# Twelve weight panels loaded early in the macaron block, u projected with its tokens as the stationary side, and three gate panels ahead of keys(1)

## The chip, the cores and the metric

One Trainium2 chip, all 8 cores, float32 data throughout. Each core runs the same program on its own roll of the 512 tokens and keeps 64 of them as its own. The metric is the device time in microseconds of the slowest core. No core talks to another.

## What is computed

A block of three parts on x (512 tokens, width 1024): FFN1 (width 2816), a token mixer, FFN2, each with a modulation that comes from c through a matrix `w_ada`, a residual and a layer norm. Cut to what matters here:

```python
h = x * (1.0 + mod(0, 1)) + mod(0, 0)
x = layer_norm(ALPHA * x + 0.5 * mod(0, 2) * swiglu(h, ffn1_w_in[l], ffn1_w_out[l]), ...)
h = x * (1.0 + mod(1, 1)) + mod(1, 0)
z = h @ w_mix_in          # u (512), q (512), six k/v parts (128 each), 24 head gates, two branch gates (1024 each)
y_a = pool_mixer(u) @ w_branch_a
y_b = nsa_attention(q, k..., v..., g_nsa, ...) @ w_branch_b
y = (g_a * y_a + g_b * y_b) @ w_mix_out
x = layer_norm(ALPHA * x + mod(1, 2) * y, ...)
h = x * (1.0 + mod(2, 1)) + mod(2, 0)
x = layer_norm(ALPHA * x + 0.5 * mod(2, 2) * swiglu(h, ffn2_w_in[l], ffn2_w_out[l]), ...)
```

`pool_mixer` takes running means of u over 2 to 16 tokens, so a core needs u for its 64 own tokens and for the 16 before them (the halo).

## The kernel before, in words

FFN1 and the keys and values are computed on every core for all 512 tokens; all that follows (u, q, gates, attention output, mixing, FFN2) is computed for the 64 own tokens only.

**Weights split in two.** FFN1 and the k/v weights come in panels of 128 x 1024 through two buffers `raw`. ScalarE rounds each to `w_hi` (L1117), GpSimd makes `w_lo` (L611), TensorE multiplies three ways (L645 to L647). Beside this, 256 KB pieces of `w_ada` come into `ada_raw` and VectorE adds them up (L1567). SyncE issues all of it in one order: a raw panel, then its pieces of `w_ada` (`ada_units`).

**The ring.** From the mixer on, weights are used once, straight from a ring of 32 slots of 512 KB: 111 panels in the order of use. Panels 0 to 7 are u and q, then 16 branch gate panels with the small `pool_w` (256 KB) among them as number 13, then branch_a 4 (25 to 28), branch_b 4, mix_out 8, and FFN2 in two kinds (384 or 512 KB). `ring_panel` (L506) waits until the slot's last user is done (`ring_used`), then issues on SyncE's queue. Slots lie in memory that other stages leave: 8 where `h_hi` was (H1), 2 in the FFN1 activations (ACT), 4 in X, 6 in `raw`, `w_hi` and `w_lo` (W), 8 where `k_hi` was (H2), 4 in the rest of `w_hi`, `w_lo` (V).

**What holds the ring back.** Panels 0 to 7 go out during the second product of FFN1, one after each raw panel 14 to 21 of its 24 (`RING_EARLY`, L183, L551). Then SyncE's order is: the k/v panels, the weights `w1k` and `w1v` of the compressor (2 MB each), panels 8 and 9, panels 10 to 17 as `own_inputs` gives its slots free, panels 18 to 21 once X is free, panel 22 once `keys(1)` is done (`panels_used`, L582), and panel 28 once `values` is done (L586). From there on a panel i waits only for panel i - 32.

**TensorE's order** around the change (L888 to L893): `first_ffn()`, `keys(0)` (keys of the last 256 tokens), `own_inputs()` (L776: for each of 8 k, u as four products with 128 weight columns stationary and 80 tokens moving, L783; q as two products with the 64 own tokens stationary, L786), `keys(1)`, `values()`, then the compressor (L918), the head gates (L928) and attention, between whose steps `branch_gates` (L903) puts gate panels: 3, 1 and 1 at three places (`GATES_AT`), 11 in the loop over the last units. `project` (L751) does a panel as two products of 512 columns (L755, L756), one on either half of the result's partitions.

**The norm ahead of the keys.** `norm_halves` on VectorE (L1519) and ScalarE (L1212) works on half of the tokens at a time: VectorE normalizes tile m of X (L1503, L1505), ScalarE scales it into `hh` (L1229) and rounds that to `k_hi` (L1232), GpSimd or VectorE makes `k_lo` (L616, L1516), and `keys` waits for each `k_lo`. VectorE then makes `h_own`, the 80 tokens of `own_inputs`, from X (L1542, L1544), and after the second half `x_own` (L1712, L1714).

Of the kernel before, what the change touches and what calls it, by code (L numbers as in the profile page):

```python
# [21 lines left out]
F32 = mybir.dt.float32  # L22
# [100 lines left out]
GATES_EARLY = 5  # L123
GATES_AT = (0, 3, 4, GATES_EARLY)
# [9 lines left out]
for _kind, _part in FFN2_ORDER:  # L134
# [3 lines left out]
    else:  # L138
# [8 lines left out]
GATE_BANK = (7, 1)  # L147
# [32 lines left out]
           + [o + 4096 * i for o in (O_RAW, O_WHI + 2 * 4096, O_WLO + 2 * 4096) for i in range(2)]  # L180
           + [O_H2 + 4096 * i for i in range(SLOTS_H2)] + [o + 4096 * i for o in (O_WHI, O_WLO) for i in range(2)])

RING_EARLY = {14 + i: i for i in range(SLOTS_H1)}  # L183


RING_LAP = ([SLOTS_H1 + i for i in range(SLOTS_ACT)] + list(range(SLOTS_H1))
            + list(range(SLOTS_H1 + SLOTS_ACT, RING)))


def ring_slot(i):  # L190

    return i if i < SLOTS_H1 else RING_LAP[(i - SLOTS_H1) % RING]


def freed_by(i):

    return max((j for j in range(max(i - RING, 0), i) if ring_slot(j) == ring_slot(i)), default=-1)


def landed_count(i):  # L200

    last = min(i - i % 2 + 1, N_RING - 1)
    return 16 * sum(ring_slot(j) // 2 == ring_slot(i) // 2 for j in range(last + 1))
# [36 lines left out]
def over_tokens(cols, n):  # L240

    return cols.rearrange("p (m o) -> p m o", o=1).broadcast_to([P, KT, n])


def build(nc, xT, cols, ada_w, ada1, ffn1_in, ffn1_out, kv_w, w1, w2, pos, ident_in,
          core_in, dist_in, ln_rows_in, mix_w, gate_w, pool_w, branch_a, branch_b, mixout_w, ffn2_in, ffn2_out, out):
    with ExitStack() as ctx:
# [18 lines left out]
        hh = at("hh", [P, KT, T], O_ADARAW)  # L266
# [13 lines left out]
        ring = [at(f"ring{i}", [P, 1024], RING_AT[i]) for i in range(RING)]  # L280
# [8 lines left out]
        o_part = at("o_part", [P, N_PAIRS, HEAD], B + 10240)  # L289
        pads = at("pads", [P, 4, OWN + HALO], B + 14336)  # L290
# [200 lines left out]
        def _(sp):  # L491
# [14 lines left out]
            def ring_panel(i):  # L506
                src, width = stream[i]
                need(sp, ring_used, freed_by(i) + 1)
                sp.dma_start(ring[ring_slot(i)][:, 0:width], src).then_inc(ring_landed[ring_slot(i) // 2], 16)
# [36 lines left out]
            for i in range(OUT_PANELS):  # L546
# [4 lines left out]
                if i in RING_EARLY:  # L551

                    sp.wait_ge(panels_used, IN_PANELS)
                    ring_panel(RING_EARLY[i])

# [16 lines left out]
            for i in range(SLOTS_H1, N_RING):  # L572
                if i == 2 * SLOTS_H1 + SLOTS_ACT:

                    sp.wait_ge(own_made, 2)
                    sp.wait_ge(h_hi_done, 3 * KT)
                if i == 2 * SLOTS_H1 + SLOTS_ACT + SLOTS_X:

                    sp.wait_ge(h_low_pool, N_LOW_POOL)
                    sp.dma_start(dist[:, :], dist_in[:, :]).then_inc(dist_landed, 16)  # L580

                    sp.wait_ge(panels_used, B_KV + GROUP)  # L582
                    sp.wait_ge(split_done, N_PANELS)
                if i == 2 * SLOTS_H1 + SLOTS_ACT + SLOTS_X + SLOTS_W:
# [13 lines left out]
        def _(gp):  # L598
# [15 lines left out]
            def low(h, m):  # L614
                gp.wait_ge(h_hi_done, KT * (h + 1) + m + 1)
                gp.tensor_tensor(k_lo[:, m, tokens_of(h)], hh[:, m, tokens_of(h)], k_hi[:, m, tokens_of(h)].bitcast(F32),  # L616
# [24 lines left out]
        def _(pe):  # L641
# [105 lines left out]
            def landed(i):  # L747

                pe.wait_ge(ring_landed[ring_slot(i) // 2], landed_count(i))
# [26 lines left out]
            def own_inputs():  # L776

                pe.wait_ge(own_made, 1)
                for k in range(KT):
                    w = landed(R_UQ + k)  # L780
                    for g in range(4):
                        to = (HALO + OWN) * g
                        pe.matmul(psum[:, U_BANK, to:to + HALO + OWN], w[:, g * P:(g + 1) * P], h_own[:, k, :],  # L783
                                  start=(k == 0 and g == 0), stop=(k == KT - 1 and g == 3))
# [3 lines left out]
                    ins.then_inc(ring_used, 1)  # L788

            def values():  # L790
# [100 lines left out]
            own_inputs()  # L891
            keys(1)
            values()  # L893


# [1134 lines left out]
```

## Time and profile before

| | us |
|---|---|
| median of 3 runs (597.57 to 598.56) | 598.15 |
| time of the profiled execution | 600.77 |
| its span on the slowest core (core 4) | 598.9 |
| spans of the 8 cores | 594.9 to 598.9 |
| TensorE busy, of the span | 572.9 (96%) |
| VectorE, ScalarE, GpSimd busy | 302.1, 178.2, 203.8 |
| DMA: moved, mean rate | 140.19 MB, 234 GB/s |

The page cuts the span into 40 slices of 15 us. Two of its lines matter: the share of the 16 DMA engines, and what they moved.

```profile
PE   6999999999999999999999999999999999999763
...
DMA  8993767868556566565666778639999999999992
GB/s 217 333 323 101 205 185 219 252 222 215 158 199 210 170 186 207 192 180 178 201 201 201 191 211 237 164 79 285 307 314 325 332 314 327 330 328 323 326 328 87
```

Each digit is a share in tenths, 9 for 90% or more; the GB/s stand slice by slice.

### The profile page before, as it was taken

The numbers are of one execution on the slowest core, as the hardware profiler recorded it, in microseconds if no ns is written. First come the engines' busy times: TensorE is split into PE (matmuls) and PEld (weight loads), VectorE is DVE, ScalarE is ACT, GpSimd is POOL, SyncE is SP. The second block draws the span as 40 slices with busy tenths as digits, with TensorE's granted clock in tenths as the row PEclk, the third lists the DMA queues.
The fourth block names the chain that finished last, engine by engine and source line by source line (L and its number), as shares of the span: only waits on it lengthen the run. The fifth ranks groups of instructions, "written<-read, shape, count | busy, mean of one in ns | idle before, by whom it ended". The sixth has DMA issues, their size and how long they took to land.

```text
span 598.9 us, 7781 instructions; the slowest of 8 cores (594.9 to 598.9 us)
## 1 busy us (share of the span) xinstructions
PE 572.9 (96%) x3098; PEld 421.4 (70%) x3098; DVE 302.1 (50%) x486; ACT 178.2 (30%) x266; POOL 203.8 (34%) x104
## 2 busy tenths in 40 slices
PE   6999999999999999999999999999999999999763
PEld 3777887887887887887887887899896653533211
DVE  3454597885565665665388574159341621320002
ACT  3444734323323322323222122337212422200010
POOL 0332356454444444444444554546324000000000
PEclk9799999999999999999999999999999999999998
DMA  8993767868556566565666778639999999999992
GB/s 217 333 323 101 205 185 219 252 222 215 158 199 210 170 186 207 192 180 178 201 201 201 191 211 237 164 79 285 307 314 325 332 314 327 330 328 323 326 328 87
DMA packets 49907, 140.19 MB, mean 234 GB/s; under 512 B 5328, under 2 KB 10320, under 8 KB 48464
## 3 DMA queue, kind: packets, MB, share of 16 engines
q1 hardware_dynamic: 49728, 139.63, 75.7%
q8 instruction: 24, 0.39, 0.3%
q10 hardware_dynamic: 144, 0.08, 0.1%
q14 instruction: 11, 0.09, 0.1%
HBM read 139.42 MB, written 0.26 MB: 233 GB/s over the span
## 4 chain that ended last, share of the span: by engine, by line
PE 89%; DMA 8%; DVE 1%; SPq 1%; POOL 1%; ACT 0%; issue 0%; DVEq 0%; ACTq 0%
PE psum L645 22%; PE psum L646 21%; PE psum L647 21%; PE psum L755 11%; DMA ring<-in_ffn_out 3%; DMA ring<-in_ffn_in 2%; DMA ada_first<-in_ada 2%; PE psum L684 1%; PE psum L967 1%; PE psum L783 1%; PE psum L918 1%; PE psum L899 1%; PE psum L786 1%; PE psum L663 1%; PE psum L801 1%; PE psum L800 1%
## 5 line engine op out<-in xcount | busy, mean ns | idle before, releaser
L611 POOL TENSOR_TENSOR w_lo<-raw,w_hi 128x1024 fp32r<-128x1024 f32 x74 | 185.6, 2511 | 233.9 <-ACT w_hi L1117 233.7
L1567 DVE SCALAR_TENSOR_TENSOR acc<-ada_raw,cact,acc 128x512 f32<-128x512 f32 x98 | 125.5, 1316 | 32.3 <-DMA ada_raw<-in_ada_w 32.2
L645 PE MATMUL psum<-h_hi,w_hi 128*128 128x512 f32 x352 | 138.7, 394 | 0.0
L646 PE MATMUL psum<-h_lo,w_hi 128*128 128x512 f32 x352 | 137.2, 390 | 0.0
L647 PE MATMUL psum<-h_hi,w_lo 128*128 128x512 f32 x352 | 137.1, 389 | 0.0
L1117 ACT ACTIVATE w_hi<-raw 128x1024 fp32r<-128x1024 f32 x74 | 77.8, 1052 | 65.6 <-DMA raw<-in_ffn_out 34.4
L645 PEld LDWEIGHTS psum<-h_hi,w_hi 128*128 128x128 f32 x352 | 66.1, 188 | 17.9 <-issue 4.1
L647 PEld LDWEIGHTS psum<-h_hi,w_lo 128*128 128x128 f32 x352 | 66.1, 188 | 13.9
L646 PEld LDWEIGHTS psum<-h_lo,w_hi 128*128 128x128 f32 x352 | 66.1, 188 | 13.3
L645 PE MATMUL psum<-act_hi,w_hi 128*128 128x512 f32 (+1 forms) x198 | 73.0, 368 | 0.0
L647 PE MATMUL psum<-act_hi,w_lo 128*128 128x512 f32 (+1 forms) x198 | 72.4, 366 | 0.0
L646 PE MATMUL psum<-act_lo,w_hi 128*128 128x512 f32 (+1 forms) x198 | 72.4, 365 | 0.0
L755 PE MATMUL psum<-ring,h 128*64 128x512 f32 (+1 forms) x96 | 39.7, 561 | 4.4 <-DMA ring<-in_ffn_in 2.9
L645 PEld LDWEIGHTS psum<-act_hi,w_hi 128*128 128x128 f32 x198 | 37.3, 189 | 7.2 <-issue 1.2
L646 PEld LDWEIGHTS psum<-act_lo,w_hi 128*128 128x128 f32 x198 | 37.4, 189 | 6.0
L647 PEld LDWEIGHTS psum<-act_hi,w_lo 128*128 128x128 f32 x198 | 37.3, 189 | 6.0
L756 PE MATMUL psum<-ring,h 128*64 128x512 f32 (+1 forms) x96 | 39.7, 561 | 0.0
L1181 ACT ACTIVATE act_hi<-scr 128x512 fp32r<-128x512 f32 x21 | 13.3, 633 | 87.8 <-DVE scr L1589 87.8
L1584 DVE SCALAR_TENSOR_TENSOR scr<-scr,psum 128x512 f32<-128x512 f32 x22 | 15.0, 684 | 47.2 <-ACT scr L1187 47.2
L755 PEld LDWEIGHTS psum<-ring,h 128*64 128x64 f32 x96 | 12.4, 137 | 29.3 <-issue 20.9
L755 PE MATMUL psum<-ring,actT 128*64 128x512 f32 x44 | 20.7, 600 | 7.1 <-DMA ring<-in_ffn_out 7.1
L1187 ACT ACTIVATE scr<-psum 128x512 f32<-128x512 f32 x22 | 13.0, 593 | 43.4 <-PE psum L647 43.4
(295 smaller groups left out, 697.0 us busy)
## 6 DMA issues: line engine op xcount, KB each, us to landing
ada_raw<-in_ada_w SPq DMA_DIRECT2D x112, 256.0 KB, 5.3
raw<-in_ffn_in SPq DMA_DIRECT2D x44, 512.0 KB, 4.3
ring<-in_ffn_in SPq DMA_DIRECT2D x32, 512.0 KB, 13.5
ring<-in_mix_w SPq DMA_DIRECT2D x24, 512.0 KB, 11.9
ring<-in_ffn_out SPq DMA_DIRECT2D x22, 512.0 KB, 17.8
ada_first<-in_ada SPq DMA_DIRECT2D x8, 1024.0 KB, 14.8
raw<-in_ffn_out SPq DMA_DIRECT2D x16, 448.0 KB, 4.2
ring<-in_ffn_in SPq DMA_DIRECT2D x16, 384.0 KB, 15.9
```

The source lines that it names most:

```text
L611: gp.tensor_tensor(w_lo[:, p % 4, :], raw[:, p % 2, :], w_hi[:, p % 4, :].bitcast(F32), ALU.subtract).then_inc(split_done, 1)
L645: pe.matmul(o_, w_hi[:, wslot, ws], xh, start=first, stop=False)
L646: pe.matmul(o_, w_hi[:, wslot, ws], xl, start=False, stop=False)
L647: return pe.matmul(o_, w_lo[:, wslot, ws], xh, start=False, stop=last)
L663: ins = pe.matmul(psum[32 * q:32 * q + 32, 6, 0:2 * P], one_col[:, first:first + 32], acc[:, n % ADA_SLOTS, 2 * P * q:2 * P * q + 2 * P], ...
L755: pe.matmul(psum[0:OWN, b, 0:half], tokens, w[:, col:col + half], start=first, stop=last)
L756: return pe.matmul(psum[OWN:2 * OWN, b, 0:half], tokens, w[:, col + half:col + width], start=first, stop=last)
L1117: act.activation(w_hi[:, p % 4, :], raw[:, p % 2, :], ACT.Copy).then_inc(split_hi, 1)
L1181: act.activation(act_hi[:, c - 1, :], scr[:, (c - 1) % 2, :], ACT.Copy).then_inc(act_hi_done, 1)
L1187: act.activation(scr[:, c % 2, :], bank(b), ACT.Tanh, scale=0.5).then_inc(tanh_done, 1)
L1567: dve.scalar_tensor_tensor(a, ada_raw[:, b, :], sc, a, ALU.mult, ALU.add).then_inc(ada_used, 1)
L1584: dve.scalar_tensor_tensor(scr[:, c % 2, :], scr[:, c % 2, :], 1.0, bank(b), ALU.add, ALU.mult).then_inc(gated, 1)
```

## The change

1. The ring's first twelve panels are early ones, not eight. Panels 0 to 3 get four new slots in the memory of `ada_raw` and its sums (free once the modulation is summed); they are issued after raw panels 20 to 23 of FFN1's second product, and wait for the last use of that memory. Panels 4 to 11 take the eight H1 slots and are issued after raw panels 12 to 19. The new slots are used once.
2. `hh`, which lay there, is gone: ScalarE scales X in place. Since X is then overwritten, `x_own` is made by ScalarE ahead of it, in eight activations of 64 columns (`keep_own`), and `h_own` is copied by VectorE.
3. `own_inputs` projects u with the own tokens stationary and the weights moving: two products of 256 columns for the 64 own tokens, and four of 128 columns on 32 stationary columns for the halo. The result has tokens in its partitions, so VectorE copies it to `u_rows` and TensorE turns it back with three transposes in `values`.
4. `GATES_AT` becomes (3, 6, 7, 8): three gate panels go between `own_inputs` and `keys(1)`. They are summed in bank 5, and bank 7 takes over the turns that bank 5 had. `pool_w` becomes panel 16. The loop over the last units keeps 8 gate panels instead of 11.
5. SyncE's waits follow: panel 18 now waits for the low parts too, the wait for the k/v splits moves to the `raw` slots (panel 26), and ScalarE splits one panel more ahead of each square in FFN1's second product.

```diff
-GATES_EARLY = 5
-GATES_AT = (0, 3, 4, GATES_EARLY)
+GATES_EARLY = KT
+GATES_AT = (3, 6, 7, GATES_EARLY)
...
-GATE_BANK = (7, 1)
+GATE_BANK = (5, 1)
+TURN_BANK = (4, 7)
...
-RING_EARLY = {14 + i: i for i in range(SLOTS_H1)}
...
+SLOTS_ADA = 4
+EARLY = SLOTS_ADA + SLOTS_H1
+RING_EARLY = {12 + i: SLOTS_ADA + i for i in range(SLOTS_H1)} | {OUT_PANELS - SLOTS_ADA + i: i for i in range(SLOTS_ADA)}
+RING_LAP = ([SLOTS_H1 + i for i in range(SLOTS_ACT)] + list(range(KT - SLOTS_ADA))
+            + list(range(SLOTS_H1 + SLOTS_ACT, RING)) + list(range(KT - SLOTS_ADA, SLOTS_H1)))
...
@@ own_inputs
-                    for g in range(4):
-                        to = (HALO + OWN) * g
-                        pe.matmul(psum[:, U_BANK, to:to + HALO + OWN], w[:, g * P:(g + 1) * P], h_own[:, k, :],
-                                  start=(k == 0 and g == 0), stop=(k == KT - 1 and g == 3))
+                    for i in range(2):
+                        pe.matmul(psum[OWN * i:OWN * i + OWN, U_BANK, 0:2 * P], h_own[:, k, HALO:],
+                                  w[:, 2 * P * i:2 * P * i + 2 * P], start=(k == 0), stop=False)
+                    for g in range(4):
+                        pe.matmul(psum[32 * g:32 * g + 32, U_BANK, 2 * P:3 * P], h_own[:, k, 0:32],
+                                  w[:, g * P:(g + 1) * P], start=False, stop=(k == KT - 1))
@@ values, at t == 2
                         pe.wait_ge(q_twice_made, 1)
+                        turn_rows(U_BANK, u_rows[:, :])
@@ TensorE's order
             own_inputs()
+            branch_gates(0, GATES_AT[0])
             keys(1)
@@ norm_halves on ScalarE
+                def keep_own(m):
+
+                    act.activation(x_own[:, m % 4, m // 4, :], X[:, m, OWN0:T], ACT.Identity,
+                                   bias=mod[:, 3, m:m + 1], scale=mod[:, 2, m:m + 1]).then_inc(x_scaled, 1)
...
                     act.wait_ge(xhat_done, KT * (h + 1) + m + 1)
-                    to = psum[:, LOW_BANK, 0:HALF] if m in LOW_DVE[h] else hh[:, m, tokens_of(h)]
+                    if h == 0:
+                        keep_own(m)
+                        act.wait_ge(x_scaled, KT + m + 1)
+                    to = psum[:, LOW_BANK, 0:HALF] if m in LOW_DVE[h] else X[:, m, tokens_of(h)]
@@ norm_halves on VectorE
-                link(dve.tensor_tensor(h_own[:, :, :], X[:, :, OWN0 - HALO:T], over_tokens(mod[:, 0, :], HALO + OWN),
-                                       ALU.mult))
-                dve.tensor_tensor(h_own[:, :, :], h_own[:, :, :], over_tokens(mod[:, 1, :], HALO + OWN),
-                                  ALU.add).then_inc(own_made, 1)
+                dve.tensor_copy(h_own[:, 1:5, :], X[:, 1:5, OWN0 - HALO:T])
+                dve.wait_ge(h_made, 2 * (KT - 1))
+                dve.tensor_copy(h_own[:, 6:8, :], X[:, 6:8, OWN0 - HALO:T]).then_inc(own_made, 1)
@@ after norm_halves on VectorE
-            link(dve.tensor_tensor(own, X[:, :, OWN0:T].rearrange("p (h c) t -> p h c t", h=2), by_tile(mod[:, 2, :]),
-                                   ALU.mult))
-            dve.tensor_tensor(own, own, by_tile(mod[:, 3, :]), ALU.add).then_inc(own_made, 1)
...
+            dve.tensor_copy(u_rows[:, :], psum[:, U_BANK, 0:3 * P])
```

**SyncE's queue**, from the end of FFN1's second product to the end of `values`. Before (ring0 to ring7 are the H1 slots, ring8 and ring9 ACT, ring10 to ring13 X, ring14 to ring19 W, from ring20 on H2):

```order
L509 DMA ring8_87<-in_mix_w 128x1024
L509 DMA ring9_88<-in_mix_w 128x1024
L509 DMA ring0_79<-in_mix_w 128x1024 [waits ring_used]
L509 DMA ring7_86<-in_mix_w 128x1024 [waits ring_used]
L509 DMA ring10_89<-in_mix_w 128x1024 [waits h_hi_done,own_made]
L509 DMA ring13_92<-in_mix_w 128x1024
L580 DMA dist_136<-in_dist 128x512 [waits h_low_pool]
L509 DMA ring14_93<-in_mix_w 128x1024 [waits split_done,panels_used]
L509 DMA ring19_98<-in_branch_a 128x1024
L509 DMA ring20_99<-in_branch_a 128x1024 [waits panels_used]
```

Now, first at the end of FFN1's second product (ring32 to ring35 are the new slots):

```order
L514 DMA ring7_85<-in_mix_w 128x1024 [waits panels_used]
L500 DMA raw_54<-in_ffn1_out 128x896 [waits split_done]
L514 DMA ring32_110<-in_mix_w 128x1024 [waits ada_cols,ada_used,panels_used]
L500 DMA raw_54<-in_ffn1_out 128x1024 [waits split_done]
L514 DMA ring35_113<-in_mix_w 128x1024 [waits ada_cols,ada_used,panels_used]
```

Twelve ring panels are issued between raw panels here, eight before; the last four wait for the sums of `w_ada` too. Then SyncE's queue in the stretch that answers to the one before:

```order
L514 DMA ring8_86<-in_mix_w 128x1024
L514 DMA ring9_87<-in_mix_w 128x1024
L514 DMA ring0_78<-in_mix_w 128x1024 [waits ring_used]
L514 DMA ring3_81<-in_mix_w 128x1024 [waits ring_used]
L514 DMA ring10_88<-in_mix_w 128x1024 [waits h_low_pool,h_hi_done,own_made]
L514 DMA ring13_91<-in_mix_w 128x1024
L591 DMA dist_140<-in_dist 128x512 [waits ring_used]
L514 DMA ring14_92<-in_mix_w 128x1024 [waits panels_used]
L514 DMA ring17_95<-in_branch_a 128x1024
L514 DMA ring18_96<-in_branch_a 128x1024 [waits split_done]
L514 DMA ring19_97<-in_branch_a 128x1024
L514 DMA ring20_98<-in_branch_a 128x1024 [waits panels_used]
```

Four panels have gone ahead of the k/v panels; only four, not eight, are left that wait for `own_inputs`; the waits ahead of ring14 and ring20 stand where they stood, with the same six panels between them.

**TensorE**, from `own_inputs` to the start of `keys(1)` (the first and the last k). Before:

```order
L783 MATMUL psum<-h_own_127,ring0_79 128x80 [waits ring_landed0,own_made]
L783 MATMUL psum<-h_own_127,ring0_79 128x80 x3
L786 MATMUL psum<-ring0_79,h_own_127 64x256 x2
L783 MATMUL psum<-h_own_127,ring7_86 128x80 [waits ring_landed3]
L783 MATMUL psum<-h_own_127,ring7_86 128x80 x3
L786 MATMUL psum<-ring7_86,h_own_127 64x256 x2
L645 MATMUL psum<-k_hi_52,w_hi_55 128x256 [waits h_low_dve]
```

Now:

```order
L795 MATMUL psum<-ring32_110,h_own_131 64x256 [waits ring_landed14,own_made]
L795 MATMUL psum<-ring32_110,h_own_131 64x256
L798 MATMUL psum<-ring32_110,h_own_131 32x128 x4
L801 MATMUL psum<-ring32_110,h_own_131 64x256 x2
L795 MATMUL psum<-ring3_81,h_own_131 64x256 [waits ring_landed1]
L795 MATMUL psum<-ring3_81,h_own_131 64x256
L798 MATMUL psum<-ring3_81,h_own_131 32x128 x4
L801 MATMUL psum<-ring3_81,h_own_131 64x256 x2
L768 MATMUL psum<-ring4_82,h_own_131 64x512 [waits ring_landed2,xhat_done]
L769 MATMUL psum<-ring4_82,h_own_131 64x512
L768 MATMUL psum<-ring5_83,h_own_131 64x512 [waits ring_landed2]
L658 MATMUL psum<-k_hi_52,w_hi_55 128x256 [waits h_low_dve]
```

Each k has three shapes of stationary side in turn (64, 32, 64 columns) instead of two (128, 64), and six products of gate panels stand ahead of `keys(1)`.

## Rows read from the trace of the kernel before

**Rows 1.** Stretches: us, busy us (instructions) by engine, clock, DMA share, GB/s.
```profile
core 4: us, PE busy (x) PEld busy (x) DVE busy (x) ACT busy (x) POOL busy (x), PEclk, DMA share, GB/s
329.90:333.30 3.40, 3.40 (x17) 2.81 (x16) 3.40 (x2) 1.06 (x1) 3.40 (x2) 1.00 0.00 0
401.20:402.40 1.20, 1.20 (x12) 1.20 (x11) 1.13 (x4) 0.69 (x3) 1.10 (x2) 1.00 0.00 0
402.40:404.40 2.00, 1.91 (x14) 1.50 (x13) 1.97 (x6) 1.87 (x5) 2.00 (x2) 1.00 0.82 234
440.00:451.80 11.80, 11.80 (x100) 11.67 (x101) 6.75 (x16) 1.70 (x4) 1.60 (x2) 1.00 1.01 312
451.80:588.90 137.10, 124.84 (x740) 55.17 (x742) 28.64 (x92) 28.15 (x57) 4.64 (x4) 1.00 0.99 322
```

**Rows 2.** The chain of waits, last 50 us: start us, us, what.
```profile
...
551.08 14.86 DMA ring<-in_ffn_in
...
568.36 19.56 DMA ring<-in_ffn_out
...
596.10 0.40 DVEq L247
```

**Rows 3.** SyncE's waits, 400 to 460 us: total us, times, longest us.
```profile
SPq L509 <- PE psum L786: 12.6, 8, 3.6
SPq L509 <- PE psum L805: 7.3, 1, 7.3
```

**Rows 4.** SyncE's DMA issues, in order of time: start us, us, queue, line.
```profile
401.27 0.92 SPq L561 DMA_DIRECT2D raw<-in_kv_w  x2
...
412.21 1.36 SPq L509 DMA_DIRECT2D ring<-in_mix_w  x2
...
440.26 0.33 SPq L509 DMA_DIRECT2D ring<-in_mix_w  x1
...
451.78 0.33 SPq L509 DMA_DIRECT2D ring<-in_branch_a  x1
```

**Rows 5.** TensorE in `own_inputs`, in order of time; one k of eight.
```profile
417.04 1.12 PE L783 MATMUL psum<-h_own,ring 128*128 128x80 f32 x8
418.08 0.65 PE L786 MATMUL psum<-ring,h_own 128*64 128x256 f32 x4
418.67 1.12 PE L783 MATMUL psum<-h_own,ring 128*128 128x80 f32 x8
```

**Rows 6.** The chain of waits, 470 to 496 us: TensorE after 128-column work.
```profile
472.36 0.45 PE psum L899 x4
...
493.10 0.57 PE psum L755
493.68 0.42 PE psum L755
...
494.11 0.42 PE psum L755
```

**Rows 7.** TensorE in order of time: 32-column products early in the kernel.
```profile
29.09 1.07 PE L684 MATMUL psum<-ada_first,cpad 128*32 128x256 f32 x16
```

**Rows 8.** ScalarE in `keys(0)`, in order of time: idle before, and what ended it.
```profile
402.26 0.60 ACT L1229 ACTIVATE hh<-X,mod 128x256 f32<-128x256 f32 x1 [0.51 <-DVE X L1505]
...
404.95 0.60 ACT L1229 ACTIVATE hh<-X,mod 128x256 f32<-128x256 f32 x1 [0.25 <-DVE X L1505]
...
410.89 0.60 ACT L1229 ACTIVATE hh<-X,mod 128x256 f32<-128x256 f32 x1 [0.81 <-DVE X L1505]
```

**Rows 9.** GpSimd at the last low part that `keys(0)` waits for.
```profile
412.02 1.37 POOL L616 TENSOR_TENSOR k_lo<-hh,k_hi 128x256 fp32r<-128x256 f32 x1 [0.77 <-ACT k_hi L1232]
```

**Rows 10.** ScalarE, one line: ns min/median/max of a 64-wide activation.
```profile
L1356 ACT ACTIVATE h<-psum,mod x4: 395/402/409, 518.0 to 518.8; 128x64 f32<-128x64 f32 x4
```

**Rows 11.** VectorE and ScalarE in the second product of FFN1.
```profile
347.11 0.74 DVE L1614 SCALAR_TENSOR_TENSOR X<-psum,mod,X 128x512 f32<-128x512 f32 x1
...
347.89 0.63 ACT L1210 ACTIVATE scr<-X 128x512 f32<-128x512 f32 x1 [10.46 <-DVE X L1614]
```

More of the change, by code:

```diff
@@ L277, in build @@
         first_b = at("first_b", [P, 8], R + 89600)
-        ring = [at(f"ring{i}", [P, 1024], RING_AT[i]) for i in range(RING)]
+        ring = [at(f"ring{i}", [P, 1024], RING_AT[i]) for i in range(len(RING_AT))]
         B = O_RING + 4096 * SLOTS_ACT
@@ L289, in build @@
         o_part = at("o_part", [P, N_PAIRS, HEAD], B + 10240)
+        u_rows = at("u_rows", [P, 3 * P], O_SCR)
         pads = at("pads", [P, 4, OWN + HALO], B + 14336)
@@ L508, in ring_panel @@
                 need(sp, ring_used, freed_by(i) + 1)
-                sp.dma_start(ring[ring_slot(i)][:, 0:width], src).then_inc(ring_landed[ring_slot(i) // 2], 16)
+                sp.dma_start(ring[ring_slot(i)][:, 0:width], src).then_inc(ring_landed[landed_sem(i)], 16)
             def rows(w, k, col=0, width=1024):
@@ L553, in _ @@
                     sp.wait_ge(panels_used, IN_PANELS)
+                    if RING_EARLY[i] < SLOTS_ADA:
+                        sp.wait_ge(ada_used, len(ADA_UNITS))
+                        sp.wait_ge(ada_cols, sums_count(N_ADA - 1))
                     ring_panel(RING_EARLY[i])
@@ L788, in own_inputs, with turn_rows, branch_gates @@
                     ins.then_inc(ring_used, 1)
+            def turn_rows(b, src):
+                for c in range(src.shape[1] // P):
+                    ins = pe.transpose(psum[:, b, c * P:(c + 1) * P], src[:, c * P:(c + 1) * P], ident[:, :])
+                return ins
+            def branch_gates(first, end):
+                for i in range(first, end):
+                    q, k = divmod(i, KT)
+                    if k == 0:
+                        if q == 0:
+                            pe.wait_ge(xhat_done, 3 * KT)
+                        else:
+                            pe.wait_ge(pooled_made, 1)
+                    project(R_GATES[i], h_own[:, k, HALO:], GATE_BANK[q], k == 0, k == KT - 1).then_inc(ring_used, 1)
             def values():
@@ L891, in _ @@
             own_inputs()
+            branch_gates(0, GATES_AT[0])
             keys(1)
             values()
-            def turn_rows(b, src):
-                for c in range(src.shape[1] // P):
-                    ins = pe.transpose(psum[:, b, c * P:(c + 1) * P], src[:, c * P:(c + 1) * P], ident[:, :])
-                return ins
-            def branch_gates(first, end):
-                for i in range(first, end):
-                    q, k = divmod(i, KT)
-                    if k == 0:
-                        pe.wait_ge((pads_made, pooled_made)[q], 1)
-                    project(R_GATES[i], h_own[:, k, HALO:], GATE_BANK[q], k == 0, k == KT - 1).then_inc(ring_used, 1)
             pe.wait_ge(w1_landed, 32)
@@ L1515, in low @@
                 src = psum[:, SUM_BANK if k == 0 and h == 0 else LOW_BANK, 0:HALF]
+                if h == 0 and k > 0:
+                    dve.tensor_copy(h_own[:, k, :], src[:, HALF - OWN - HALO:])
                 dve.tensor_tensor(k_lo[:, k, tokens_of(h)], src, k_hi[:, k, tokens_of(h)].bitcast(F32),
@@ L1530, in norm_halves @@
                 late_tile(1)
+                dve.tensor_copy(h_own[:, 0, :], psum[:, SUM_BANK, HALF - OWN - HALO:HALF])
                 late_sum(1)
```

66 lines of the change are left out of this document (34 added, 32 removed).

## The prediction

> **What bounds the kernel now.** I began with the page's slices: the DMA share is 9 from slice 28 to the last but one, so from about 410 us to 589 us the queue never rests, while before that it is at 5 to 7 tenths. Then the chain of waits: its last 50 us hang on two long DMA pieces, 14.86 us and 19.56 us [rows 2]; TensorE, at 96% of the span, is idle for 137.10 - 124.84 = 12.3 us of the stretch after 451.8 us [rows 1]. So the stream of ring panels sets the end, and TensorE has some 12 us to spare. Third, SyncE's waits: 12.6 us in eight waits for `own_inputs` (L786), 7.3 us in one for the last product of `values` (L805) [rows 3]. That queue waits and the DMA engines still run, because they have a backlog. The question is how large it is at the two places where panels 22 and 28 are let go, 440.26 and 451.78 us [rows 4].
>
> **The backlog, in bytes.** From panel 28 on there are still owed 67 panels of 0.524 MB, 16 of 0.393 MB and 1.05 MB for `ln_rows`: 42.47 MB. From 451.8 us to 588.9 us the engines moved 137.10 x 322 = 44.15 MB [rows 1], so 1.68 MB lay before panel 28, 5.2 us, and its data began near 457.0 us. Likewise from 440.0 us 3.68 + 44.15 = 47.83 MB were moved [rows 1] against 45.62 MB owed from panel 22 on: a backlog of 2.21 MB, 7.1 us at 312 GB/s.
>
> **The change, part by part.**
>
> *Four panels earlier.* They leave the full stretch and are moved in FFN1's second product: 2.10 MB, at 312 GB/s 6.7 us of credit. But panel 22 still waits for the end of `keys(1)` and panel 28 for the end of `values`, and the same panels stand ahead of each. The backlog of 2.21 MB at 440 us shrinks to 0.11 MB, so the engines run dry at about 440.4 us. The credit then is what is left after two dry spells, and their length hangs on when TensorE ends `keys(1)` and `values`.
>
> *own_inputs.* One k takes 418.67 - 417.04 = 1.63 us: 1.04 for u, 0.59 for q [rows 5], eight of them 13.0 us. The q products show what 64 stationary columns cost with 256 moving: a panel's pass of 512 columns takes 0.43 us next to its like and 0.57 us after 128-column work [rows 6], so a change of shape costs about 0.15 us, and the q pair is 0.43 + 0.15. The new k is 0.43 for u (it follows q in the same shape), 0.15 + 0.21 for the halo (four products of 128 columns side by side, half of a 256-column pair), 0.15 + 0.43 for q: 1.37 us. Eight times 0.26 is 2.1 us less. Bounds: 1.07 us if no change of shape costs anything (4.5 us less), 1.5 us if the halo products overlap less (1.0 us less). I take 1.37, as both changes are like the one that the rows price.
>
> Here a rule of the Trainium skill speaks against the change: TensorEngine Tiling (Array Packing), Key Properties, says that a change of tiling mode drains TensorE, and the new order changes it twice in each k. By that rule the k is the 1.37 us above and the total 596.4; without it the k is 1.07 us and the total 594.0. The 0.57 beside 0.42 in [rows 6] agrees with the rule.
>
> *Three gate panels ahead of keys(1).* Two passes of 0.43 us each [rows 6]: 3 x 0.86 = 2.6 us ahead of `keys(1)`, taken out of the later loop. In the loop they cost nothing before and give nothing back now, since TensorE is not the bound there; ahead of `keys(1)` they delay both releases of the ring.
>
> *Three transposes in values.* Four take 0.45 us [rows 6], three 0.34 us, ahead of the release of panel 28 alone.
>
> *ScalarE's eight extra activations.* A 64-wide one takes 0.40 us to its end [rows 10], and the next waits for it: 8 x 0.42 = 3.4 us in a chain that now idles 0.51, 0.25 and 0.81 us for VectorE [rows 8]. So tile 7 is 1.8 us late. Its low part ends at 413.39 us [rows 9], and TensorE takes it at 414.07 us (`own_inputs` begins at 415.51 us, less twelve products of 0.12), which hides 0.7 us. VectorE's low part of tile 5 waits for ScalarE and stands ahead of the statistics and tile 7, which puts back some 0.4 us. I take 1.5 us of delay; bounds 0 (only the 0.3 us from start to start count) and 2.7 us (none of the idle time absorbs any).
>
> *Edits at no cost.* VectorE's copies of `h_own` are shorter than the two passes they replace; `x_own` leaves VectorE where nothing waited for it; its new copy `u_rows` falls in its idle time behind `own_inputs`; the turn of q waits for `pads`, which VectorE makes two steps earlier. The first gate of the second group now comes right behind `pool_w`'s products and waits some 0.5 us for `pooled`; that, and a loop with less filler, is covered by TensorE's 12.3 idle us. If that cover were gone, each would count in full.
>
> *Sum.* `keys(1)` ends at 440.26 + 1.5 - 2.1 + 2.6 = 442.3 us. Data follow an issue by about 1.15 us: issued at 401.27 [rows 4], nothing moved until 402.40 [rows 1]. First dry spell 440.4 to 443.4 us: 3.0 us. Six panels, 3.15 MB at 312 GB/s, take 10.1 us, to 453.5. `values` ends at 451.78 + 1.5 - 2.1 + 2.6 + 0.3 = 454.1 us, data flow from 455.3: second dry spell 1.8 us. Panel 28's data begin at 455.3 instead of 457.0 us, and from there 42.47 MB run as before: **1.7 us less**. The span goes from 598.9 to 597.2 us; the profiled execution took 600.77 us, the median of the shown runs is 2.6 us below that, at 598.15, and so goes to 596.4 us.
>
> By the skill's DMA: Bandwidth & Descriptors, Anatomy of one DMA, the fixed cost of a DMA is about 2.0 us; were that the lag after each dry spell in place of 1.15, the total would be 597.3. [Rows 1, 4] show 1.15 us to the first data.
>
> **Rivals.**
>
> *A, the narrow products do not overlap* (slower). If the four halo products run one after the other, they take 0.85 us a k instead of 0.21, and the k is 2.01 us: 5.1 us later at both releases. Panel 28's data begin at 460.4 us, 3.4 us later than before: 601.5 us. It decides slower from a k of about 1.75 us on. Against it: sixteen 32-column rows of 256 columns took 1.07 us [rows 7], a quarter of a one-by-one run. For it: those rows have twice the columns to hide the loads behind.
>
> *B, the credit is eaten* (no change). ScalarE's chain costs its 2.7 us and the halo 0.1 us a k more: panel 28's data begin at 457.3 us, 598.4 us. For it: VectorE, ScalarE and GpSimd are all nearly full in `keys(0)`, and [rows 9] show GpSimd at 1.37 us for one low part.
>
> *C, shapes change for free* (faster): the k is 1.07 us, 4.1 us back, 594.0 us.
>
> *D, the queue never runs dry*, since my bytes are off: the full 6.7 us, 591.5 us. The two rates differ by 3% only, so I give it little.
>
> *E, the early loads hurt FFN1*. Panels are issued from raw panel 12 on, beside `w_ada`. Already now VectorE finishes a tile late there (347.11 us) and ScalarE idles 10.46 us for it [rows 11]. Two more panels are 3.3 us of transfer, but 3.4 us without any just ahead of it (329.9 to 333.3 us [rows 1]) take them up, and ScalarE now splits one panel earlier. If a stall of 2 us came all the same: 598.4 us.
>
> **How the numbers follow.** A measurement of this kernel tells 0.2%, 1.2 us, from no change. Forecast (596.4 us, own range 594.6 to 598.2) 0.55: most of it faster, some within 0.2%. C 0.13, D 0.05, B 0.14, A 0.07, E 0.06. Faster is 0.42 of the forecast with C and D: 0.60. Same is 0.13 of the forecast, 0.10 of B and 0.03 of E: 0.26. Slower is the rest: 0.14. The range takes in C and B with the unknown costs around them: 593.2 to 599.2 us; it leaves out D and A.
>
> **What would show it.** In the profile after: slices or windows with a DMA share below 0.9 between 438 and 444 us and between 452 and 456 us; the last ring data some 1.7 us earlier; SyncE's wait ahead of panel 28 no shorter than now; a k of `own_inputs` at 1.37 us from start to start; `own_inputs` beginning 1.5 us later; twelve ring panels landed before the k/v panels. I am wrong if the DMA share stays at 1.0 through both releases (D), if a k takes over 1.75 us (A), or if TensorE idles before 400 us (E).

## The result, and the profile after

| | kernel before | changed kernel |
|---|---|---|
| median of 12 runs, us | 598.54 | 600.12 |
| lowest to highest | 597.57 to 599.83 | 599.46 to 602.71 |
| profiled execution: time, span | 600.77, 598.9 (core 4) | 601.61, 599.7 (core 6) |

The ratio is 1.0028 [1.0019, 1.0037]: **slower by some 1.6 us**, where I had forecast 1.7 us faster. Ratios, here and below, are taken from the executions in which no die ran at a lower clock; the medians beside them are of all executions.

The plan of TensorE came out as worked out. TensorE in `own_inputs` of the changed kernel, in order of time, answers to [rows 5]:

```profile
419.07 0.60 PE L795 MATMUL psum<-ring,h_own 128*64 128x256 f32 x4
419.60 0.43 PE L798 MATMUL psum<-ring,h_own 128*32 128x128 f32 x8
419.96 0.65 PE L801 MATMUL psum<-ring,h_own 128*64 128x256 f32 x4
420.44 0.60 PE L795 MATMUL psum<-ring,h_own 128*64 128x256 f32 x4
```

One k is 420.44 - 419.07 = 1.37 us, where it was 1.63. Its parts are less exact than their sum: from start to start 0.53, 0.36 and 0.48 us, where 0.43, 0.36 and 0.58 had been added up. By the Trainium skill's TensorEngine Tiling (Array Packing), Key Properties, a change of tiling mode drains the engine; the trace agrees, with 1.37 us against the 1.07 worked out for changes that cost nothing.

The stretches of the changed kernel's core 6 around the two releases (start and end us, length, busy time of each engine, granted clock, share of the DMA engines, GB/s) answer to [rows 1]:

```profile
440.00:442.00 2.00, 2.00 (x19) 2.00 (x19) 0.00 (x0) 0.00 (x0) 0.99 (x1) 1.00 0.27 104
442.00:445.10 3.10, 3.10 (x28) 3.10 (x27) 1.79 (x5) 1.09 (x2) 2.47 (x2) 1.00 0.03 3
445.10:454.50 9.40, 9.40 (x81) 9.40 (x80) 4.96 (x12) 0.60 (x1) 3.46 (x3) 1.00 0.95 326
456.40:457.10 0.70, 0.70 (x10) 0.44 (x7) 0.00 (x0) 0.00 (x0) 0.00 (x0) 1.00 0.00 0
457.10:589.90 132.80, 120.79 (x710) 52.95 (x708) 28.62 (x92) 27.57 (x56) 0.31 (x1) 1.00 0.97 321
```

and SyncE's issues of panels 22 and 28 there, to [rows 4]:

```profile
443.15 0.33 SPq L514 DMA_DIRECT2D ring<-in_mix_w  x1
...
454.98 0.33 SPq L514 DMA_DIRECT2D ring<-in_branch_a  x1
```

On this core the queue does run dry twice, ahead of panel 22's data (until 445.1 us) and of panel 28's (until 457.1). The last line checks the bytes: with nothing left before panel 28, 132.80 x 321 = 42.63 MB were moved against the 42.47 owed. But these data begin at 457.1 us, where [rows 1] put them at 457.0 and the forecast at 455.3. An issue into the empty queue brought its first data after 445.1 - 443.15 = 1.9 us and 457.1 - 454.98 = 2.1 us, not after the 1.15 us of [rows 1, 4]. That is no fixed cost of an issue, though. On core 7, whose queue restarts 3.2 us before that of core 6, the two issues, and the stretches behind the first of them, are

```profile
439.99 0.33 SPq L514 DMA_DIRECT2D ring<-in_mix_w  x1
451.82 0.33 SPq L514 DMA_DIRECT2D ring<-in_branch_a  x1
```

```profile
440.00:440.90 0.90, 0.90 (x10) 0.90 (x9) 0.82 (x2) 0.90 (x2) 0.82 (x2) 1.00 0.00 0
440.90:443.70 2.80, 2.80 (x26) 2.80 (x25) 2.63 (x8) 0.18 (x1) 2.72 (x3) 1.00 0.98 296
```

so the data follow after 0.9 us, and after the second issue as well. It is so in each of the pairs 0 and 1, 2 and 3, 4 and 5, 6 and 7: behind panel 22 the first data take 0.9 us on the core that restarts first, and 1.9 to 2.1 us on the other, whose partner is streaming by then. Panel 22 lands 3.6 to 3.8 us behind its issue on the four first cores and 5.2 to 5.7 us on the four others. Behind panel 28 it is the same, 0.9 to 1.0 us on the first four; of the others cores 2 and 6 run dry as well, cores 0 and 5 do not. The slowest core is one that comes second.

The Trainium skill's DMA: Bandwidth & Descriptors, Anatomy of one DMA, puts the fixed cost of a DMA issued by GpSimd near 2.0 us, most of it between the last byte and the semaphore; no run here measures that split. These DMAs are SyncE's, and 0.9 to 2.1 us is the time to their first data, so this is another quantity than the prediction's sentence took it for.

SyncE's waits between 400 and 460 us on that core answer to [rows 3]:

```profile
SPq L514 <- PE psum L801: 13.1, 4, 10.1
SPq L514 <- PE psum L660: 11.2, 1, 11.2
...
SPq L514 <- PE psum L838: 7.9, 1, 7.9
```

The wait for `values` (L838) has 7.9 us where it had 7.3; the one for `keys(1)` (L660) has 11.2 us. On this core both are now waits that the DMA engines feel. The chain still ends on two long DMA pieces, as in [rows 2]:

```profile
552.64 15.57 DMA ring<-in_ffn_in
...
570.63 17.96 DMA ring<-in_ffn_out
```

**The slowest core is not the mean core.** The spans of some of its cores, with the mean granted clock:

```profile
core 0: 597.9 us, clock 0.993
core 1: 594.7 us, clock 0.996
core 2: 598.0 us, clock 0.990
...
core 4: 593.9 us, clock 0.995
...
core 6: 599.7 us, clock 0.990
```

Cores 2 and 6 are the latest (core 0 next to 2), and they are the two on which TensorE waited in FFN1's second product for VectorE's sums of `w_ada`; on core 6 (what waited for what: us, times, longest):

```profile
PE psum L768 <- DMA ring<-in_ffn_out: 6.8, 7, 1.3
PE psum L768 <- DMA ring<-in_ffn_in: 3.7, 5, 1.2
...
PE psum L676 <- DVE acc L1596: 1.2, 1, 1.2
```

The profile of the kernel before has the same stall, 1.3 us, on its core 3, so the change did not bring it; the kernel e11 below, with the loads of the kernel before, has it on two cores, with 1.4 and 2.9 us. And the mean over the eight cores of the end of that product is 401.00 us, against 401.04 before.

### The profile page after: what moved, and what is told of

The parts are those of the page before. It is cut to its first block, busy times and chain, and to the rows that moved or that the text cites. A ratio compares the mean times of both kernels' runs of the same rounds, so it can differ in the third digit from the quotient of the medians.

```text
span 599.7 us, 7863 instructions; the slowest of 8 cores (593.8 to 599.7 us)
## 1 busy us (share of the span) xinstructions
PE 572.1 (95%) x3133; PEld 417.5 (70%) x3133; DVE 291.5 (49%) x487; ACT 181.6 (30%) x274; POOL 201.1 (34%) x104
## 4 chain that ended last, share of the span: by engine, by line
PE 79%; DMA 10%; DVE 4%; ACT 2%; issue 2%; POOL 1%; SPq 1%; DVEq 0%; ACTq 0%
PE psum L658 19%; PE psum L659 18%; PE psum L660 18%; PE psum L768 11%; DMA ring<-in_ffn_out 3%; DMA ring<-in_ffn_in 3%; DMA ada_raw<-in_ada_w 3%; DMA ada_first<-in_ada 2%; PE psum L985 1%; PE psum L697 1%; DVE acc L1596 1%; PE psum L935 1%; PE psum L808 1%; POOL w_lo L624 1%; PE psum L801 1%
## 5 line engine op out<-in xcount | busy, mean ns | idle before, releaser
L660 PE MATMUL psum<-h_hi,w_lo 128*128 128x512 f32 x352 | 137.1, 389 | 0.0
L1596 DVE SCALAR_TENSOR_TENSOR acc<-ada_raw,cact,acc 128x512 f32<-128x512 f32 x98 | 110.5, 1162 | 34.4 <-DMA ada_raw<-in_ada_w 34.1
L660 PEld LDWEIGHTS psum<-h_hi,w_lo 128*128 128x128 f32 x352 | 66.1, 188 | 14.1
L660 PE MATMUL psum<-act_hi,w_lo 128*128 128x512 f32 (+1 forms) x198 | 72.4, 366 | 0.0
L660 PEld LDWEIGHTS psum<-act_hi,w_lo 128*128 128x128 f32 x198 | 37.3, 189 | 6.1
```

Source lines behind the costliest of these rows:

```text
L660: return pe.matmul(o_, w_lo[:, wslot, ws], xh, start=False, stop=last)
L1596: dve.scalar_tensor_tensor(a, ada_raw[:, b, :], sc, a, ALU.mult, ALU.add).then_inc(ada_used, 1)
```

## The experiments

Each kernel below was timed beside the kernel before on the same chip, and the four of a group share one chip. The chips differ: the kernel before has a median of 598.8 us on the first, 601.3 on the second, 601.2 on the third and 596.3 on the fourth. So groups are compared by ratios, and by stages counted from the end of FFN1's second product (**F**, mean of the eight cores; 401.04 us in the first profile). All stage figures are means over the eight cores of one profiled execution, from the issue and landing of single ring panels. The changed kernel was run on two chips only, in the first comparison (1.0028) and in e4 (1.0015), so what a run of another group gains against it is a range.

My theory after the result, D: the queue stands empty at panel 28, so the time follows the end of `values` one to one. Its rivals stand in the expectations.

### First group: which part of the change costs, and is there a backlog?

**e0**, the kernel before unchanged.

> The kernel before itself, run again for the spans of its cores in many executions. Theory D (the queue runs dry): in the kernel before, each core's queue of panels is full through keys and values, so every core is paced by the same memory and the two cores that share a half of the memory (0 and 1, 2 and 3, 4 and 5, 6 and 7) end within about 2 us of each other; in the changed kernel they end 4 to 6 us apart, since each core's last panels start when its own values end. Rival P (the cores' spread is there in both): the pairs of the kernel before are 4 to 6 us apart as well. Time within 0.2% of 598.5 by either.

Median 598.61 us, 1.0004 [0.9992, 1.0016]. In 26 timed executions of the kernel before, two cores of a pair ended 2.2 us apart on average; in 12 of the changed kernel 3.3 us: neither the 4 to 6 us that theory D gave the changed kernel nor the 4 to 6 us that rival P gave both. This profile matters more than I had thought, since the mean core's span is 595.05 us in it and 597.66 us in the profile that I had worked from: there the stream was slower than it usually is, and the backlog larger.

**e1**, no gates ahead of the keys:

```diff
-GATES_AT = (3, 6, 7, GATES_EARLY)
+GATES_AT = (0, 3, 4, GATES_EARLY)
```

> The changed kernel with no gate panel ahead of the second half of the keys; three follow the compression's gates, as in the kernel before. Theory D: keys and values end 2.6 us earlier (panel 28 is issued at about 452.4 instead of 455.0 on the core that ends last), the queue still stands empty there, so all of it comes through: 597.5, 0.2% faster than the kernel before and 0.4% faster than the changed one. Rival P (a dry spell of one core is bandwidth for its partner, so only the bytes count): within 0.5 us of the changed kernel, 599.6 to 600.6. Rival F (early panels disturb the first feed-forward block): 599.5 to 600.5 too, since nothing of that is touched.

Median 597.61 us, 0.9976 [0.9962, 0.999]. Close to theory D: 2.6 us of gates are 2.3 us of time against e4, 3.1 us against the first comparison, each uncertain by about 1 us. P and F, with no gain, are out. Panel 28 is issued 48.90 us after F instead of 51.46.

**e2**, eight early panels:

```diff
-SLOTS_ADA = 4
+SLOTS_ADA = 0
...
-                    sp.wait_ge(ring_used, SLOTS_ADA)
+                    sp.wait_ge(ring_used, 4)
```

> The changed kernel with eight early panels, the four extra slots unused; the early panels' places, the gates ahead of the keys and the new form of the block's own products stay. Theory D: the queue then has some 4.5 us of work left when panel 28 is issued at about 455, is never empty, and the last panel lands where it does in the kernel before: 598.5 (598.0 to 599.2), though TensorE's end of the values is as late as in the changed kernel. Rival F (twelve early panels cost the first block more than eight do): 598.0 to 598.7 too, but then the keys start about 0.9 us earlier than the changed kernel's. Rival T (the loss is in the tail, not at the queue): 600.0 to 600.5, as the changed kernel.

Median 602.17 us, 1.0054 [1.0033, 1.0075]: no theory had this. On core 3, which ended last, TensorE's waits between 424 and 430 us are

```profile
PE psum L768 <- DMA ring<-in_mix_w: 2.0, 2, 1.6
```

for gate panels that are no longer early: TensorE gets to them before they have landed. Panel 28 is issued 53.47 us after F, 2.0 us later than in the changed kernel, and landed 4.6 us behind its issue, as from an empty queue. So the four extra panels are what lets gates stand ahead of the keys at all. And my 4.5 us of work left was wrong: I had taken all of the 7.7 us from issue to landing on core 4 for a backlog, and an empty queue needs 4.2 to 5.0 us of them (mean of eight cores).

**e3**, without ScalarE's eight copies (x_own is then not made):

```diff
-                    if h == 0:
-                        keep_own(m)
-                        act.wait_ge(x_scaled, KT + m + 1)
...
                 make_first(0)
-                keep_own(0)
```

> The changed kernel without ScalarE's eight copies of the core's own tokens (x_own), so the branch's residual rows are left out of the result. Theory D: keys(0) ends 1.2 us earlier, panel 28 is issued 1.2 us earlier, and the time falls by that: 598.9. Rival P: 599.8 to 600.4, no change against the changed kernel.

Median 598.82 us, 1.0008 [0.9995, 1.0022]; 598.9 was expected. `own_inputs` begins 12.99 us after F, where the changed kernel has 14.13 and the kernel before 12.89. The copies on ScalarE cost TensorE 1.2 us. What they cost the kernel is 1.2 us against the first comparison and 0.4 us against e4, with intervals that overlap; only e6 shows it beside e4 on one chip, together with the gates.

### Second group: is it the last restart, and do the gains add up?

**e4**, the changed kernel again.

> The changed kernel again, beside the kernel before on the same chip, for the spans of its cores. Theory D (the queue stands empty when panel 28 is issued): 600.0 (599.6 to 600.5); the mean core ends 1.0 us later than in the kernel before and the last core 1.5 us later. Rival C (the first comparison came from the chip's cores at a lower clock): within 0.5 us of the kernel before.

Median 602.48 us against 601.31: 1.0015 [1.0003, 1.0028]. Among the timed runs the mean core ended 0.3 us later than in the kernel before (597.73 and 597.43), the last core 0.8 us (600.48 and 599.70), two of a pair 3.0 us apart instead of 2.1. Theory D's 1.0 and 1.5 are too large. Rival C had foreseen less than 0.5 us, which the mean core meets and the last core does not; the slowdown is there again, though its interval begins just above 1. Core 1 ended last, at 601.3 us, and is again one on which TensorE had waited for `w_ada`:

```profile
PE psum L676 <- DVE acc L1596: 2.5, 1, 2.5
```

**e5**, the gates between keys and values:

```diff
-            branch_gates(0, GATES_AT[0])
             keys(1)
+            branch_gates(0, GATES_AT[0])
             values()
```

> The changed kernel with its three gate panels between the second half of the keys and the values, instead of ahead of the keys. Panel 22 is issued 2.6 us earlier, panel 28 at the same time. Theory D, in the form that only the last restart counts: the first empty stretch shrinks by 2.6 us, the second grows by as much, panel 28 lands where it does in the changed kernel, 599.7 to 600.4. Rival S (each restart of the queue costs by itself): with one restart fewer 0.8 us or more is gained, 599.3 or less.

Median 602.2 us, 1.0013 [1.0002, 1.0024], as e4. Panel 22 is issued 2.6 us earlier (37.05 us after F, e4 39.63) and nothing comes of it. Rival S expected 0.8 us for a restart saved, and none shows; what counts is when panel 28 is issued, behind `values`.

**e6**, gates back and no copies (x_own is not made): both edits above.

> Both edits at once: no gates ahead of the keys, and ScalarE's eight copies of the core's own tokens left out (so the branch's residual rows are missing in the result). Theory D, queue still empty when panel 28 is issued: the two gains add up, 2.5 + 1.25 us below the changed kernel, 596.3. Rival B (with the values 3.9 us earlier the queue has work left again, so the bytes bound it): 597.2 to 597.8, as with the gates back alone.

0.9951 [0.9936, 0.9966]: 0.64%, 3.8 us, below e4 beside it, where the sum of both was 3.75. They add up, and rival B is out.

**e7**, gates back, copies 0 and 5 put off:

```diff
-                    if h == 0:
+                    if h == 0 and m not in LOW_DVE[0]:
                         keep_own(m)
-                        act.wait_ge(x_scaled, KT + m + 1)
+                        act.wait_ge(x_scaled, KT + m - (m > 5))
...
-                keep_own(0)
...
                 for m in range(1, KT):
                     make(1, m)
+                    if m in (3, 5):
+                        keep_own((m - 3) * 5 // 2)
```

> A whole kernel: no gates ahead of the keys, and two of ScalarE's eight copies of the core's own tokens (tiles 0 and 5, whose source nothing overwrites) put off until the tiles of the other half are made. Theory D: 2.5 us from the gates and two eighths of 1.25 us from the copies, 597.3, 0.2% below the kernel before. Rival B: 597.6, as with the gates back alone; the two can't be told apart by the time, only by the start of the block's own products, 0.3 us earlier by D.

Median 599.02 us against 601.31: 0.9961 [0.9947, 0.9975]. It beats both kernels, and by more than the 0.2% that either theory gave. `own_inputs` begins 13.65 us after F, 0.5 us earlier, where 0.3 was expected.

### Third group: filling the empty stretches

The slots of gate panels that are used up ahead of the keys are free at about 428 us, but the ring takes them at the end of its lap. Two, or four, of them put further forward in the lap:

```diff
-            + list(range(SLOTS_H1 + SLOTS_ACT, RING)) + list(range(KT - SLOTS_ADA, SLOTS_H1)))
+            + list(range(SLOTS_H1 + SLOTS_ACT, SLOTS_H1 + SLOTS_ACT + SLOTS_X)) + [4, 5]
+            + list(range(SLOTS_H1 + SLOTS_ACT + SLOTS_X, RING)) + [6, 7])
```

This is e9; SyncE's waits for `keys(1)` and for `values` move on by the same two panels. e8 has the two slots behind the six W slots; e10 has all four ahead of them, and `GATES_AT = (4, 6, 7, GATES_EARLY)`.

> The changed kernel, but slots 4 and 5 (their gate panels 8 and 9 are used up ahead of the keys) come next in the ring behind the six slots that wait for the keys, instead of at the end of the lap: panels 28 and 29 can be issued behind panel 27, and it is panel 30 that waits for the end of the values. Theory D: the second empty stretch (2.0 us on the mean core: panels 22 to 28 land 11.5 us apart, and six panels take 9.5 us at the 1.59 us of the tail) goes, the first stays: 1.9 us below the changed kernel, 0.05% below the kernel before.

0.9977 [0.9963, 0.9992]: more than expected. The landing of the panel that waits for `values` is 6.8 us behind its issue instead of 4.2 to 5.0, so there the second empty stretch is gone.

> The changed kernel, but the two slots come next in the ring ahead of the six that wait for the keys: panels 22 and 23 are issued at about 429, and fill the first empty stretch (4.0 us on the mean core: panels 21 and 22 land 5.6 us apart where a panel takes 1.59), and panel 30 is the one that waits for the values. Theory D: panel 30 lands at 456.7 on the mean core instead of 459.9, 3.2 us below the changed kernel, 0.3% below the kernel before.

0.9964 [0.9947, 0.9981]: as expected. Panel 30 landed at 457.6 us, e4 had it at 460.9.

> As the last, with four gate panels ahead of the keys (8 to 11, all of them early loads) and all four of their slots next in the ring. Keys and values end 0.86 us later, panels 22 to 25 are issued at about 430, and panel 32 waits for the values: it lands at 457.5 on the mean core, where the changed kernel has it at 463.0. Theory D: 5.5 us below the changed kernel, 0.65 to 0.7% below the kernel before. Rival E (some other engine bounds the tail once the queue is that far ahead): the gain stops at about 3 us.

0.996 [0.9941, 0.9979], where 0.9935 was expected. Panel 32 landed at 458.6 us (e4: 464.2) and panel 50 at 487.9 (493.5), 5.6 us earlier or 5.2 counted from F, as theory D has it. But panel 60 landed at 507.1, and in e9 at 507.4: the lead is gone within ten panels. The stretch from 485 to 500 us, of e10's core 3 and then of e1's core 7 (columns as above):

```profile
485.00:500.00 15.00, 14.96 (x84) 7.03 (x82) 3.64 (x11) 5.22 (x10) 0.00 (x0) 1.00 0.87 282
```

```profile
485.00:500.00 15.00, 14.96 (x86) 7.08 (x84) 3.38 (x11) 5.20 (x10) 0.00 (x0) 1.00 0.99 344
```

In e10 the DMA engines pause again (share 0.87), while TensorE is full. Panels 51 to 54 of e10 land 4.6 to 5.3 us behind their issue, as from an empty queue. There panel i waits for panel i - 32 to be used up by TensorE, and TensorE's pace there is no matter of the queue: panel 60 is issued 96.1 us after F in the changed kernel, e1, e8 and e9, 96.2 in e10. It is a **second limit**. Panel 60 landed 10.7 to 11.9 us behind its issue in the kernel before, 11.5 to 12.1 in the changed one, and 9.8 to 9.9 in e1, e9 and e10.

> The kernel before with six idle products of 64 x 512 between the block's own products and the second half of the keys (into a free bank, read by nobody): 2.6 us of TensorE time in the place where the change puts its gates, with the loads as they were. Theory D: the queue has work left when panel 28 is issued (its landing is 6.1 to 6.8 us behind its issue, where an empty queue takes 4.2 to 4.6), so 1.5 to 2.6 us of the 2.6 are absorbed: slower by 0.0 to 0.2%. Rival L (the values' end passes to the time in every kernel): slower by 0.43%.

```diff
             own_inputs()
+            pe.wait_ge(xhat_done, 3 * KT)
+            for i in range(6):
+                pe.matmul(psum[OWN * (i % 2):OWN * (i % 2) + OWN, 5, :], h_own[:, i, HALO:],
+                          h_own[:, :, :].rearrange("p k t -> p (k t)")[:, 0:512], start=True, stop=True)
             keys(1)
```

1.0005 [0.9989, 1.002]: panel 28 is issued 51.73 us after F instead of 49.16, 2.6 us later. Its landing, 57.08 us after F, is only 1.1 to 1.9 us later than in the two profiles of the kernel before, the mean core of the timed runs 0.9 us later, and the median by 0.05%. The kernel before takes up most of what costs the changed kernel some 0.4 to 0.5% (e1 against it); rival L is out.

### Fourth group: is the second limit real?

The same six products (bank 2), now behind `values`, where they delay no release of panels 22 to 32 but all of the attention: in e10 (e16) and in the changed kernel (e17). A first try of both (e12, e13), with the kernel before with the six products (e14) and without (e15), fell on a chip on which every one of them took over 635 us, and told nothing.

> The version with four slots ahead, with six idle products of 64 x 512 (2.6 us of TensorE time, read by nobody) behind the values, ahead of the attention. Cause K (panel 60 lands 9.9 us behind its issue there, as in all versions with an early queue, so nothing is left to absorb): all of it shows, 2.6 us above that version, 1.0003 of the kernel before. Cause V (only the end of the values decides): no change, 0.996.

> The changed kernel with the same six idle products behind the values. Cause K: panel 60 lands 11.6 to 12.1 us behind its issue in the changed kernel, 1.7 to 2.2 us above the 9.9 of the early versions, so 0.4 to 0.9 us of the 2.6 show: 1.003 of the kernel before. Cause V: no change, 1.002.

e16: 1.0052 [1.0031, 1.0073]. e17: 1.0059 [1.0041, 1.0078]. Cause V, by which e16 is at 0.996, does not fit. Cause K is right in kind up to panel 60: in e16 panel 32 is issued as in e10 (52.3 us after F), panel 60 2.5 us later (98.7), and it lands 9.8 us behind its issue, so 108.5 us after F instead of 106.1. The last panel lands 1.1 us later than in e10 (184.9 and 183.8 us after F), not 2.5. The window of e16's core 4:

```profile
485.00:500.00 15.00, 15.00 (x89) 7.76 (x90) 4.04 (x13) 4.43 (x10) 0.00 (x0) 1.00 0.79 221
```

In size cause K missed both. This chip has the kernel before at 596.3 us, and e10 and the changed kernel were not run on it, so how much of the 0.5% is these 2.6 us isn't measured. In e17 too panel 60 landed 9.7 us behind its issue, where K had expected some slack. So on the chip with the fastest stream both versions with these products start the rest of the stream when TensorE lets panel 60 go; that this alone makes up the 0.5% is not shown.

## Why the prediction was wrong

| term | predicted | measured (mean of eight cores) |
|---|---|---|
| one k of `own_inputs` | 1.37 us | 1.37 |
| `own_inputs` later, by ScalarE | 1.5 us | 14.13 - 12.89 = 1.24 |
| three gates | 2.6 us | 2.56 (e1) |
| release of panel 22 | + 2.04 us | 39.63 - 37.64 = 1.99 |
| release of panel 28 | + 2.3 us | 51.46 - 49.16 = 2.30 |
| issue to first data, empty queue | 1.15 us | 0.9 to 1.0 (first core of a pair), 1.9, 2.1 (core 6) |
| backlog at panel 28, before | 4.07 us | 1.1 to 2.6 |
| landing of panel 28 | - 1.7 us | + 0.1 and + 0.9 |

The backlog row holds, as predicted, the 5.2 us from the issue of panel 28 (451.78) to its data (457.0) less the 1.15 us of an empty queue; as measured, the time from issue to landing in two profiles of the kernel before, 6.8 and 6.1 us, less the 4.2 to 5.0 us of the changed kernel. The last row is the landing after F, set against the mean of the two before: 55.96 and 55.22 us before, 55.67 and 56.45 after. That is some +0.5 us, less than the 0.7 us by which the two profiles of the kernel before differ.

**What held.** What the change does to TensorE, to 0.3 us in each term; that the queue runs dry, the first time on all eight cores and the second time on six; that `values`, not the bytes, then sets when panel 28 lands. A, C and D are out by the rows: k is 1.37 us, and the queue is empty. B, nearest in time, is out by its mechanism: ScalarE's chain cost 1.24 us, not 2.7. E is out in size, since the stall is on single cores of both kernels.

**The step that failed** is "Panel 28's data begin at 455.3 instead of 457.0 us, and from there 42.47 MB run as before". The term that was mis-sized is the backlog at panel 28: 4.07 us of work were to be left there, and with the release 2.3 us later 1.7 us were to be gained. The mean core had 1.1 to 2.6 us, about what the later release takes away. Both ends of the difference were off.

- *455.3.* The lag after an issue was taken from one restart [rows 1, 4], at 1.15 us. It is 0.9 us on the core of a pair that restarts first, but on core 6, which comes second, it was 1.9 and 2.1 after panels 22 and 28: 0.8 to 1.0 us more. And FFN1 ended 0.9 us later on core 6 than it had on core 4 before (403.5 and 402.6 us), with the stall of 1.2 us in it. That sum, 1.8 us, is the whole way from 455.3 to 457.1. The sentence with 2.0 us (597.3) had about the right lag for this core, but for another reason than the one it gave.
- *457.0.* That is core 4 of a slow-streaming execution, 2.2 us above the median. There panel 28 took 7.69 us from issue to landing, where the mean core had 6.81, and 6.07 in e0. Core 4 is also the second of its pair to issue panel 28. I credited the median with a backlog that only this execution had. Scaling the sum by "1.7 us less" onto the median hid it: a backlog is longer when the stream is slow, so it doesn't carry over.

So on the mean core the gain is gone: about +0.5 us at panel 28's landing, within what two profiles differ by, and +0.3 us in span (e4). **The rest, up to the 0.9 to 1.6 us of the slowest core,** stays open. My reading was: the kernel before has a backlog that takes up a core's stall or late start, the changed one has none, so what each core is late by in `values` reaches its end. For it: in its two profiles the last core (6, then 1) had the stall of 1.2 and 2.5 us, and of the 2.6 us in e11 the kernel before passes on 0.9 to the mean core. But the profiles do not confirm it. A core ends 1.15 us later for each us that its FFN1 ends later in the changed kernel's two profiles, and 0.85 us in the two of the kernel before (straight lines through 16 cores each, taken from the mean of their profile, uncertain by 0.13 and 0.23), which is no clear difference; and in e1, where panel 28 also lands as from an empty queue, two cores of a pair end only 2.3 us apart. The sharing within a pair, by which the second core waits longer for its data, is the rival, and no run separates the two. Why one chip gave 0.28% and another 0.15% stays open; the intervals overlap.

Even with a right sum at panel 28 the forecast had little room. Panel 60 landed 10.7 to 11.9 us behind its issue before, and never under 9.7 in any version timed above: one to two us of lead are all that the ring can carry past it, as long as TensorE's work up to there is the same. e10 had 5.6 us of lead at panel 50 and kept 2 to 3. But 1.7 us would still have fitted: in e1 panel 28 lands 53.5 us after F, 2.1 us earlier than the mean of the two before, and the time is 1.4 us lower.

## What to carry to other kernels

An earlier load is worth at most what the queue still holds where it is next released, and that is issue-to-landing less what an empty queue needs (here 4.2 to 5.0 us on the mean core, 3.6 on the first core of a pair and about 5 on the second), not the bytes behind it times the rate in one execution. Once a change spends this backlog, each microsecond ahead of the release costs about in full (e1, e6). Take the spans of all cores, and more than one profile, before working out a difference of two microseconds. When slots come free early, check that the ring hands them out early too (e9), and look for the next place where the ring is full before promising the whole gain (e10).

## What the runs showed of the hardware

Two cores of a pair share a rate. In the changed kernel's profile, 442 to 446 us, core 4 and then core 5 (columns as above):

```profile
442.00:444.00 2.00, 2.00 (x19) 2.00 (x19) 1.88 (x6) 0.00 (x0) 2.00 (x2) 1.00 1.04 424
444.00:446.00 2.00, 2.00 (x20) 2.00 (x19) 1.91 (x5) 0.60 (x1) 0.69 (x1) 1.00 1.05 385
```

```profile
442.00:444.00 2.00, 2.00 (x19) 2.00 (x19) 1.91 (x5) 0.00 (x0) 1.84 (x3) 1.00 0.61 141
444.00:446.00 2.00, 2.00 (x19) 2.00 (x18) 1.88 (x6) 0.00 (x0) 2.00 (x2) 1.00 1.02 260
```

While core 5 moved 141 GB/s, core 4 moved 424, where both get some 320 in the steady stream; the DMA share reads 1.04 in one and 1.02 in the other at 424 and 260 GB/s, so a full share says nothing of the rate. A dry stretch of one core is thus partly its partner's gain. It also shows in a restart: in both profiles of the changed kernel, in all four pairs, panel 22 lands 3.5 to 3.8 us behind its issue on the core that issues it first and 4.7 to 5.7 us on the other. Whether that is why the mean core lost less than the last one was not tested.
